# A sparse-attention stage reordered: turns, compressed softmax, scaling and query rounding

## The chip, the cores and the metric

The kernel runs on one core of a Trainium2 chip. The metric is the device time of one execution, in microseconds (us). Single-precision products are made of three passes over rounded parts: an operand x is split into x_hi (rounded to fp32r) and x_lo (the rest), and a product is x_hi·w_hi + x_hi·w_lo + x_lo·w_hi.

## The reference, cut to what matters

Two small transformer blocks run one after the other on 512 tokens of width 1024. The change touches only the sparse-attention mixer ("odd" stage), which has 16 query heads of width 64, in two groups that share keys and values:

```
q, kc, vc, ks, vs, kw, vw, gl = split(h @ w_in)            # q scaled by 64**-0.5
k_cmp, v_cmp = compress_blocks(kc), compress_blocks(vc)    # 31 blocks of 32 tokens, stride 16
for each block of 128 queries:
    s_c = q @ k_cmp - slope * dist_c          # masked
    p_c = softmax(s_c) * valid_c;  o_c = p_c @ v_cmp
    s_s = q @ ks - slope * dist               # top 16 of 8 blocks: all keys, causal
    o_s = softmax(s_s) @ vs
    s_w = q @ kw - slope * dist               # window of 512: causal as well
    o_w = softmax(s_w) @ vw
    o = g0 * o_c + g1 * o_s + g2 * o_w        # sigmoid gates per head
return o @ w_out
```

So each head has two full causal softmaxes over 512 keys (a = 0 and a = 1 below) and one small one over 31 compressed keys.

## The kernel before, in words

Eight stages follow each other: even, ffn_a, odd, ffn_b, pool, ffn_c, diff, ffn_d. Weights come in units of 128 x 1024 through SP's queue; ACT rounds each unit (`act_split`, L367), DVE forms its rest (`dve_split`, L375), and TensorE (PE) multiplies (`pe_feature`, L391 to L393, three matmuls a tile, eight tiles a projection). Every engine has its own program written in order by hand, and counts on semaphores order them between engines.

In the odd stage four key and value projections come first. DVE scales the first two (`scaled_to`, L1566), adds the position table `cmp_pos` (L1679), and PE compresses them (L1309). POOL's queue loads four tables for this at the start of the stage (L1737 to L1740), and the semaphore `cmp_loaded` counts three of them: the 2 MB `cmp_w1`, then `cmp_w2`, then `cmp_pos`. DVE waits for all three (L1672) ahead of its first `scaled_to`. PE's third projection writes the bank that this `scaled_to` reads.

Then `attention` runs over eight pairs of heads (n), z = 0, 1 within a pair, and for each pair over five steps s. `NSA_STEPS` says which softmax a and which block of 128 queries t a step holds; query block t sees 128(t+1) keys. For each step:

- PE makes the scores (`scores`, L1329), in banks 2 to 5, two steps alternating;
- DVE adds the bias and finds the least (`least`, L1582), which writes `nsa_probs`;
- ACT takes the exponential with its row sum (`exponentials`, L1467);
- DVE divides the gate by the sum (`share`, L1599 and L1601), one step later;
- POOL multiplies the probabilities by that share (`scale`, L1724);
- PE turns them by 128 x 128 transposes (`turn`, L1338), five turns for each a, in banks 1 and 6 alternately;
- ACT or DVE takes a turned bank to SBUF (`take`, L1473 and L1607);
- PE multiplies with the values into bank 7 (`first_values` L1371 and L1365, `other_values` L1365).

The compressed softmax goes beside it: scores (L1347), `take_compressed` with bias (L1613), `compressed_least`, one exponential (L1478), `compressed_share` (L1630 to L1634), `compressed_scale` on POOL (L1730, L1734), `compressed_turn` (L1355). The compressed scores and compressed turn are also "turns": they use banks 1 and 6 in the same alternation, and a turn must wait until the bank used two turns before it has been taken. `turns_at` lists which turns stand in which step; those of pair n-1 end in pair n's steps 0 to 2.

The next pair's queries are projected between the steps (`QUERY_TILES`: 2, 2, 1, 3, 0 tiles after steps 0 to 4), scaled by DVE (`scaled_to`), rounded by ACT (`round_queries`, L1460), and their rest formed by DVE (`low_queries`, L1570).

The order of one step on an engine is fixed by its `attention`. On PE: all turns of the step, then its scores, then values of pair n-1, then query tiles. On DVE: `share` of the step before, (in step 2) `compressed_share`, (in step 4) `scaled_to` of the next queries, then the takes, (in step 4) `low_queries` and `low_output`, then `least`. In step 0 PE does two turns of pair n-1, then the compressed scores of pair n, then the scores; DVE does `share` of the last step of pair n-1, then the takes.

Of the kernel before, what the change touches and what calls it, by code (L numbers as in the profile page):

```python
# [145 lines left out]
cmp_loaded cmp_w1_v_loaded valid_loaded alibi_loaded0 alibi_loaded1 cmp_bias_loaded0 cmp_bias_loaded1 odd_zeroed cmp_kv_blocks key_by_act key_lo  # L146
cmp_product cmp_silu cmp_k_by_act cmp_k_lo odd_values cmp_repeated cmp_v q_hi_ready q_lo_ready
nsa_scores nsa_least nsa_exp nsa_share nsa_scaled nsa_turned nsa_taken_by_act nsa_taken_by_dve nsa_values cmp_softmax cmp_exp cmp_masked
# [1092 lines left out]
QUERY_TILES = (2, 2, 1, 3, 0)  # L1241
# [41 lines left out]
def count_turns():  # L1283
    out, order, taken = {}, [], {"act": 0, "dve": 0}
    for n in range(NSA_PAIRS + 1):
        for s in range(5):
            for key in turns_at(n, s):
                by = {"scores": "dve", "probs": "act"}.get(key[1], "act" if (key[-1] + key[1] if len(key) == 3 else 0) % 2 == 0 else "dve")
                taken[by] += 1
                before = order[-2] if len(order) > 1 else None  # L1290
                out[key] = Turn(len(order), by, taken[by], before)
                order.append(out[key])
    return out
# [9 lines left out]
def pe_odd(k, e, w):  # L1303
# [29 lines left out]
    def turn(n, a, u):  # L1333
        bank = bank_of((n, a, u))
        w.wait_ge(k.S["nsa_scaled"], 16 * n + (NSA_TILES_AFTER[2] if a == 0 else 16))
        for z, t, j, column in turn_blocks(u):
            slot, keys = NSA_PLACE[a, t]
            turned = e.transpose(bank[:, column:column + P], k.nsa_probs[:, slot, z, keys + P * j:keys + P * (j + 1)], k.ident[:, :])  # L1338
        turned.then_inc(k.S["nsa_turned"], 1)
# [47 lines left out]
    def attention():  # L1387
        for n in range(NSA_PAIRS + 1):
            queries = feature(6 + n) if n + 1 < NSA_PAIRS else iter(())
            for s in range(5):  # L1390
                for key in turns_at(n, s):
                    if key[1] == "scores":
                        compressed_scores(n)
                    elif key[1] == "probs":
                        compressed_turn(n)
                    else:
                        turn(*key)
                if n < NSA_PAIRS:
                    scores(n, s)
                if n and s < 4:  # L1400
                    (first_values if s % 2 == 0 else other_values)(n - 1, s // 2)
                for _ in range(QUERY_TILES[s]):
                    next(queries, None)
# [6 lines left out]
    w.wait_ge(k.S["cmp_loaded"], 48)  # L1410
# [41 lines left out]
def act_odd(k, e, w):  # L1452
# [38 lines left out]
    def attention():  # L1491
        for n in range(NSA_PAIRS + 1):
            queries = feature(6 + n) if n + 1 < NSA_PAIRS else iter(())
            for s in range(5):
                for key in turns_by(n, s, "act"):
                    if key[1] == "probs":
                        take_compressed(n)
                    else:
                        take(*key)
                if n < NSA_PAIRS:  # L1500
                    if s == 1:
                        compressed_exponentials(n)
                    if s == 4 and n + 1 < NSA_PAIRS:
                        round_queries(n + 1)
                    exponentials(n, s)
                for _ in range(QUERY_TILES[s]):
                    next(queries, None)
                if n and s == 3:
                    round_output(n - 1)
# [47 lines left out]
def dve_odd(k, e, w):  # L1557
# [28 lines left out]
    def share(step):  # L1586
# [10 lines left out]
        if n > 1:  # L1597
            w.wait_ge(k.S["nsa_scaled"], 16 * (n - 1))
        e.reciprocal(inv, k.nsa_stats[:, n % 2, 1, base:base + count]).then_inc(k.S["nsa_share"], 1)  # L1599
        w.wait_ge(k.S["nsa_share"], 2 * step + 1)  # L1600
        e.tensor_tensor(grid, grid, gates, MUL).then_inc(k.S["nsa_share"], 1)  # L1601

# [37 lines left out]
    def attention():  # L1640
        for n in range(NSA_PAIRS + 1):
            queries = feature(6 + n) if n + 1 < NSA_PAIRS else iter(())
            for s in range(5):
                if 0 < 5 * n + s <= 5 * NSA_PAIRS:
                    share(5 * n + s - 1)
                if n < NSA_PAIRS:
                    if s == 2:
                        compressed_share(n)
                    if s == 4 and n + 1 < NSA_PAIRS:
                        scaled_to(k.normed[:, (n + 1) % 2, :], 6 + n)  # L1650
                for key in turns_by(n, s, "dve"):
                    if key[1] == "scores":
                        take_compressed(n)
                    else:
                        take(*key)
                if s == 4:
                    if n + 1 < NSA_PAIRS:
                        low_queries(n + 1)
                    if 0 < n < NSA_PAIRS:
                        low_output(n - 1)  # L1660
                if n < NSA_PAIRS:
                    least(n, s)
                    if s == 0:
                        compressed_least(n)
                for _ in range(QUERY_TILES[s]):
# [6 lines left out]
    w.wait_ge(k.S["cmp_loaded"], 48)  # L1672
# [36 lines left out]
def pool_odd(k, e, w):  # L1709
# [8 lines left out]
    def scale(step):  # L1718
        n, s = step // 5, step % 5
        w.wait_ge(k.S["nsa_share"], 2 * (step + 1))  # L1720
        for a, t, column in NSA_STEPS[s]:
            for z in range(2):
                x = k.nsa_probs[:, s, z, column:column + P * (t + 1)]
                e.tensor_scalar(x, x, nsa_stat(k, 2, n, a, z, t), None, MUL).then_inc(k.S["nsa_scaled"], 1)  # L1724
# [12 lines left out]
    e.dma_start(k.cmp_valid[:, :, :], k.dram["cmp_valid"]).then_inc(k.S["valid_loaded"], 16)  # L1737
    e.dma_start(k.cmp_w1[:, :, :], k.dram["cmp_w1"][0]).then_inc(k.S["cmp_loaded"], 16)
    e.dma_start(k.cmp_w2[:, :, :], k.dram["cmp_w2"]).then_inc(k.S["cmp_loaded"], 16)
    e.dma_start(k.cmp_pos[:, :, :], k.dram["cmp_pos"]).then_inc(k.S["cmp_loaded"], 16)  # L1740
# [8 lines left out]
    for step in range(5 * NSA_PAIRS):  # L1749
        if step % 5 == 2:  # L1750
            compressed_scale(step // 5)
        scale(step)
# [879 lines left out]
```

## Time and profile before

| | us |
|---|---|
| median of 3 runs | 2599.76 (2597.18 to 2600.12) |
| the profiled execution's own time | 2594.54 |
| its span, first to last instruction | 2592.6 |
| PE busy in the span | 2470.1 (95%) |
| DVE, ACT, POOL busy | 1225.8, 862.5, 450.5 (47%, 33%, 17%) |
| mean granted clock of TensorE | 0.966 |

The page also divides the span into 40 slices; the odd stage, from about 716 to 1112 us, lies in slices 12 to 18 (counted from 1), and in slices 14 to 16 the granted clock is printed as 8 tenths, where it is 9 in nearly all others. Busy shares are averages over the eight stages. A granted clock of 1.00 is 2.4 GHz, 0.50 is 1.2 GHz; a window between has some of both.

### The profile page before, as it was taken

How to read it: one execution, taken by the hardware profiler on the slowest of the kernel's cores; microseconds unless marked ns; L12 is line 12 of the kernel's file. 1: busy time of each engine (PE TensorE's matmuls, PEld its weight loads, DVE VectorE, ACT ScalarE, POOL GpSimd, SP SyncE). 2: the span in 40 equal slices, each digit the busy share in tenths (PEclk: the TensorE clock that was granted, in tenths of full speed). 3: DMA queues.
4: the chain of work that ended last, by engine and by line, in shares of the span. 5: the costliest groups of instructions: out<-in, count | busy, mean ns of one | idle time of the engine just before them, and what ended most of it. 6: DMA issues, size and time to landing. Idle time of an engine off the chain costs nothing.

```text
span 2592.6 us, 28324 instructions
## 1 busy us (share of the span) xinstructions
PE 2470.1 (95%) x11428; PEld 1954.1 (75%) x11428; DVE 1225.8 (47%) x1869; ACT 862.5 (33%) x1358; POOL 450.5 (17%) x390
## 2 busy tenths in 40 slices
PE   8989999999997888999999989999999989999998
PEld 6878788888885555688888878888877767888886
DVE  5743444333334454443333355554346775555522
ACT  5323332222244444332222342222234444322221
POOL 1210011110014555211110131110011221111100
PEclk9999999999988888999999989999999999999999
DMA  4122122233241110122223212322222111223222
GB/s 145 53 70 73 49 98 90 90 96 97 92 149 35 37 37 19 49 95 91 91 96 103 95 48 96 98 92 92 93 89 73 41 33 59 90 96 98 88 95 69
DMA packets 60034, 207.46 MB, mean 80 GB/s; under 512 B 7968, under 2 KB 8224, under 8 KB 59520
## 3 DMA queue, kind: packets, MB, share of 16 engines
q1 hardware_dynamic: 57456, 193.37, 22.9%
q0 software_dynamic: 2448, 12.29, 1.4%
q8 instruction: 90, 1.47, 0.2%
q14 instruction: 40, 0.33, 0.0%
HBM read 203.53 MB, written 2.10 MB: 79 GB/s over the span
## 4 chain that ended last, share of the span: by engine, by line
PE 85%; DVE 5%; POOL 3%; ACT 3%; issue 2%; DMA 1%; POOLq 0%; SPq 0%; DVEq 0%; ACTq 0%
PE bank L391 23%; PE bank L392 23%; PE bank L393 23%; PE bank L441 1%; POOL nsa_probs L1724 1%; PE bank L443 1%; PE bank L442 1%; ACT nsa_probs L1467 1%; POOL square_sum L509 1%; PE bank L1329 1%; PE bank L1365 1%; PE bank L1985 1%; PE bank L2003 1%; PE bank L1309 1%; PE bank L1347 1%
## 5 line engine op out<-in xcount | busy, mean ns | idle before, releaser
L391 PE MATMUL bank<-x_hi,weight_hi 128*128 128x512 f32 x1824 | 749.0, 411 | 19.0 <-DVE x_lo L633 9.0
L392 PE MATMUL bank<-x_hi,weight_lo 128*128 128x512 f32 x1824 | 728.9, 400 | 0.0
L393 PE MATMUL bank<-x_lo,weight_hi 128*128 128x512 f32 x1824 | 728.1, 399 | 0.0
L375 DVE TENSOR_TENSOR weight_lo<-weight_raw,weight_hi 128x1024 fp32r<-128x1024 f32 (+3 forms) x372 | 461.6, 1242 | 537.5 <-ACT weight_hi L367 537.2
L367 ACT ACTIVATE weight_hi<-weight_raw 128x1024 fp32r<-128x1024 f32 (+3 forms) x372 | 381.1, 1025 | 455.6 <-PE bank L393 396.8
L391 PEld LDWEIGHTS bank<-x_hi,weight_hi 128*128 128x128 f32 x1824 | 347.9, 191 | 132.6 <-issue 41.3
L393 PEld LDWEIGHTS bank<-x_lo,weight_hi 128*128 128x128 f32 x1824 | 347.3, 190 | 84.8
L392 PEld LDWEIGHTS bank<-x_hi,weight_lo 128*128 128x128 f32 x1824 | 348.4, 191 | 80.6 <-issue 3.1
L509 POOL TENSOR_TENSOR square_sum<-square_sum,square 128x512 f32<-128x512 f32 x55 | 80.6, 1465 | 650.4 <-ACT square L500 648.7
L1724 POOL TENSOR_SCALAR nsa_probs<-nsa_probs,nsa_stats 128x384 f32<-128x384 f32 (+3 forms) x128 | 136.7, 1085 | 145.1 <-DVE nsa_stats L1601 145.1
L1467 ACT ACTIVATE nsa_probs<-nsa_probs,nsa_stats 128x384 f32<-128x384 f32 (+3 forms) x128 | 70.5, 551 | 88.7 <-DVE nsa_stats L1582 88.7
L611 DVE TENSOR_TENSOR residual<-residual,bank 128x512 f32<-128x512 f32 x56 | 38.5, 687 | 103.7 <-PE bank L393 103.7
L583 ACT ACTIVATE x_hi<-residual,norm_gain 128x512 fp32r<-128x512 f32 x40 | 28.9, 724 | 148.1 <-DVE residual L611 148.1
L392 PE MATMUL bank<-ffn_a_h_hi,weight_lo 128*128 128x512 f32 x176 | 69.5, 395 | 0.0
L392 PE MATMUL bank<-ffn_c_h_hi,weight_lo 128*128 128x512 f32 x176 | 69.5, 395 | 0.0
L392 PE MATMUL bank<-ffn_d_h_hi,weight_lo 128*128 128x512 f32 x176 | 69.5, 395 | 0.0
L391 PE MATMUL bank<-ffn_a_h_hi,weight_hi 128*128 128x512 f32 x176 | 69.5, 395 | 0.0
L391 PE MATMUL bank<-ffn_b_h_hi,weight_hi 128*128 128x512 f32 x176 | 69.5, 395 | 0.0
L391 PE MATMUL bank<-ffn_c_h_hi,weight_hi 128*128 128x512 f32 x176 | 69.5, 395 | 0.0
L391 PE MATMUL bank<-ffn_d_h_hi,weight_hi 128*128 128x512 f32 x176 | 69.5, 395 | 0.0
L393 PE MATMUL bank<-ffn_a_h_lo,weight_hi 128*128 128x512 f32 x176 | 69.5, 395 | 0.0
L393 PE MATMUL bank<-ffn_c_h_lo,weight_hi 128*128 128x512 f32 x176 | 69.5, 395 | 0.0
(371 smaller groups left out, 3575.7 us busy)
## 6 DMA issues: line engine op xcount, KB each, us to landing
weight_raw<-in_weights SPq DMA_DIRECT2D x332, 512.0 KB, 3.5
weight_raw<-in_weights SPq DMA_DIRECT2D x32, 384.0 KB, 3.1
cmp_w<-in_cmp_w POOLq DMA_DIRECT2D x2, 2048.0 KB, 8.5
nsa_bias<-in_alibi POOLq DMA_DIRECT2D x8, 512.0 KB, 3.9
residual<-in_x SPq DMA_DIRECT2D x8, 256.0 KB, 5.6
out<-weight_raw SPq DMA_DIRECT2D x6, 256.0 KB, 2.1
weight_raw<-in_weights SPq DMA_DIRECT2D x4, 304.0 KB, 2.7
ret_decay<-in_ret_decay POOLq DMA_DIRECT2D x1, 1024.0 KB, 5.2
```

The costliest lines, as they stand in the source:

```text
L367: e.activation(k.w_hi[u % SLOTS][:, 0:n * c], k.raw[:, u % SLOTS, 0:n * c], ACT.Copy).then_inc(k.S["weight_hi_ready"], 1)
L375: e.tensor_tensor(k.w_lo[u % SLOTS][:, 0:n * c], k.raw[:, u % SLOTS, 0:n * c], k.w_hi[u % SLOTS][:, 0:n * c].bitcast(F32), SUB).then_inc(k ...
L391: e.matmul(bank, hi[:, i, :], x_hi[:, at, :], start=(at == 0), stop=False)
L392: e.matmul(bank, lo[:, i, :], x_hi[:, at, :], start=False, stop=False)
L393: product = e.matmul(bank, hi[:, i, :], x_lo[:, at, :], start=False, stop=(at == p.tiles - 1))
L441: e.matmul(out, k.x_hi[:, at + i, rows], hi[:, i, :], start=(at + i == 0), stop=False)
L442: e.matmul(out, k.x_hi[:, at + i, rows], lo[:, i, :], start=False, stop=False)
L509: e.tensor_tensor(k.square_sum[:, :], k.square_sum[:, :], k.square[:, n % 2, :], ADD).then_inc(k.S["squares_summed"], 1)
L583: e.activation(k.x_hi[:, n, :], k.residual[:, n, :], ACT.Copy, scale=x_gain(k, after, n)).then_inc(k.S["x_hi_ready"], 1)
L611: e.tensor_tensor(k.residual[:, n, :], k.residual[:, n, :], k.bank[p.bank][:, :], ADD).then_inc(k.S["bank_read"], 1)
L1467: e.activation(x, x, ACT.Exp, bias=nsa_stat(k, 0, n, a, z, t), scale=-1.0, accum_out=nsa_stat(k, 1, n, a, z, t)).then_inc(k.S["nsa_exp"], 1)
L1724: e.tensor_scalar(x, x, nsa_stat(k, 2, n, a, z, t), None, MUL).then_inc(k.S["nsa_scaled"], 1)
```

## The change

It edits only the order of work in the odd stage, which engine does some of it, and the semaphores that go with it.

- Start of the stage: POOL's queue loads `cmp_pos` first, with a semaphore of its own, and DVE waits for that alone; PE waits for `cmp_w1` and `cmp_w2`; `cmp_valid` comes last.
- PE, step 0: the compressed scores move from ahead of the scores to behind `first_values`. In steps 2 and 4 the third turn moves behind the scores. Query tiles: 2, 2, 2, 2, 0.
- DVE, each step: the takes come first, then `share`, so that a take no longer stands behind a wait for ACT's exponentials. `low_queries` moves to the front of step 4, `scaled_to` of the next queries to the end of step 3, `take_compressed` behind `least` of step 0.
- Scaling: steps 2 and 4 (four tiles each: 4 x 256 columns; 2 x 384 and 2 x 128 columns) are scaled by DVE right behind `share`, the others by POOL. PE waits for a count of each.
- ACT: `round_queries` moves from ahead of the exponentials of step 4 to behind those of step 3.
- Takes: ACT takes turns 0, 2 and 4 of both a, DVE turns 1 and 3. Before, for a = 1, it was the other way round; so one take of a pair goes from DVE to ACT.
- POOL: `compressed_scale` stands ahead of the scaling of step 1 instead of step 2.

```diff
-QUERY_TILES = (2, 2, 1, 3, 0)
+QUERY_TILES = (2, 2, 2, 2, 0)
+SCALED_BY_DVE = (2, 4)
...
-                by = {"scores": "dve", "probs": "act"}.get(key[1], "act" if (key[-1] + key[1] if len(key) == 3 else 0) % 2 == 0 else "dve")
+                by = {"scores": "dve", "probs": "act"}.get(key[1], "dve" if key[-1] in (1, 3) else "act")
... # PE
     def turn(n, a, u):
         bank = bank_of((n, a, u))
-        w.wait_ge(k.S["nsa_scaled"], 16 * n + (NSA_TILES_AFTER[2] if a == 0 else 16))
+        w.wait_ge(k.S["nsa_scaled_by_pool"], 8 * n + (6 if a == 0 else 8))
+        w.wait_ge(k.S["nsa_scaled_by_dve"], 8 * n + (4 if a == 0 else 8))
...
-                for key in turns_at(n, s):
-                    if key[1] == "scores":
-                        compressed_scores(n)
-                    elif key[1] == "probs":
+                turns, ahead = turns_at(n, s), 2 if s in (2, 4) else 3
+                for key in turns[:ahead]:
+                    if key[1] == "probs":
                         compressed_turn(n)
-                    else:
+                    elif key[1] != "scores":
                         turn(*key)
                 if n < NSA_PAIRS:
                     scores(n, s)
+                for key in turns[ahead:]:
+                    turn(*key)
                 if n and s < 4:
                     (first_values if s % 2 == 0 else other_values)(n - 1, s // 2)
+                if s == 0 and n < NSA_PAIRS:
+                    compressed_scores(n)
                 for _ in range(QUERY_TILES[s]):
                     next(queries, None)
...
-    w.wait_ge(k.S["cmp_loaded"], 48)
+    w.wait_ge(k.S["cmp_loaded"], 32)
... # ACT
                     if s == 1:
                         compressed_exponentials(n)
-                    if s == 4 and n + 1 < NSA_PAIRS:
+                    exponentials(n, s)
+                    if s == 3 and n + 1 < NSA_PAIRS:
                         round_queries(n + 1)
-                    exponentials(n, s)
... # DVE
         e.tensor_tensor(grid, grid, gates, MUL).then_inc(k.S["nsa_share"], 1)
+        if s in SCALED_BY_DVE:
+            w.wait_ge(k.S["nsa_share"], 2 * step + 2)
+            for a, t, column in NSA_STEPS[s]:
+                for z in range(2):
+                    x = k.nsa_probs[:, s, z, column:column + P * (t + 1)]
+                    e.tensor_scalar(x, x, nsa_stat(k, 2, n, a, z, t), None, MUL).then_inc(k.S["nsa_scaled_by_dve"], 1)
...
+                if s == 4 and n + 1 < NSA_PAIRS:
+                    low_queries(n + 1)
+                for key in turns_by(n, s, "dve"):
+                    if key[1] != "scores":
+                        take(*key)
                 if 0 < 5 * n + s <= 5 * NSA_PAIRS:
                     share(5 * n + s - 1)
-                if n < NSA_PAIRS:
-                    if s == 2:
-                        compressed_share(n)
-                    if s == 4 and n + 1 < NSA_PAIRS:
-                        scaled_to(k.normed[:, (n + 1) % 2, :], 6 + n)
-                for key in turns_by(n, s, "dve"):
-                    if key[1] == "scores":
-                        take_compressed(n)
-                    else:
-                        take(*key)
-                if s == 4:
-                    if n + 1 < NSA_PAIRS:
-                        low_queries(n + 1)
-                    if 0 < n < NSA_PAIRS:
-                        low_output(n - 1)
+                if s == 2 and n < NSA_PAIRS:
+                    compressed_share(n)
+                if s == 4 and 0 < n < NSA_PAIRS:
+                    low_output(n - 1)
                 if n < NSA_PAIRS:
                     least(n, s)
                     if s == 0:
+                        take_compressed(n)
                         compressed_least(n)
+                    if s == 3 and n + 1 < NSA_PAIRS:
+                        scaled_to(k.normed[:, (n + 1) % 2, :], 6 + n)
...
-    w.wait_ge(k.S["cmp_loaded"], 48)
+    w.wait_ge(k.S["cmp_pos_loaded"], 16)
... # POOL
-    e.dma_start(k.cmp_valid[:, :, :], k.dram["cmp_valid"]).then_inc(k.S["valid_loaded"], 16)
+    e.dma_start(k.cmp_pos[:, :, :], k.dram["cmp_pos"]).then_inc(k.S["cmp_pos_loaded"], 16)
     e.dma_start(k.cmp_w1[:, :, :], k.dram["cmp_w1"][0]).then_inc(k.S["cmp_loaded"], 16)
     e.dma_start(k.cmp_w2[:, :, :], k.dram["cmp_w2"]).then_inc(k.S["cmp_loaded"], 16)
-    e.dma_start(k.cmp_pos[:, :, :], k.dram["cmp_pos"]).then_inc(k.S["cmp_loaded"], 16)
+    e.dma_start(k.cmp_valid[:, :, :], k.dram["cmp_valid"]).then_inc(k.S["valid_loaded"], 16)
...
-        if step % 5 == 2:
+        if step % 5 == 1:
             compressed_scale(step // 5)
-        scale(step)
+        if step % 5 not in SCALED_BY_DVE:
+            scale(step)
```

## Rows read from the trace of the kernel before

**Rows 1.** The waits of PE, odd stage (engine line <- releaser: us in total, times, longest):
```profile
PE bank L1347 <- DVE nsa_turned L1607: 28.1, 7, 4.1
PE bank L1355 <- POOL nsa_cmp_probs L1734: 8.3, 8, 5.5
PE bank L1338 <- DVE nsa_turned L1607: 6.3, 8, 2.1
PE bank L1338 <- POOL nsa_probs L1724: 3.9, 1, 3.9
```

**Rows 2.** Windows of one pair: us, busy (x) of PE, PEld, DVE, ACT, POOL, clock, DMA:
```profile
884.85:918.85 34.00, 28.64 (x162) 18.98 (x162) 16.90 (x57) 14.99 (x42) 19.71 (x21) 0.85 0.11 36
884.85:894.65 9.80, 9.80 (x29) 5.94 (x30) 3.95 (x10) 2.47 (x5) 4.95 (x7) 0.50 0.21 68
894.65:914.75 20.10, 18.84 (x135) 13.04 (x133) 10.18 (x36) 9.97 (x28) 14.20 (x14) 0.99 0.09 27
```

**Rows 3.** Timeline of PE: start us, us, instruction, [idle before it, releaser]:
```profile
820.04 0.79 PE L1329 MATMUL bank<-nsa_k_hi,nsa_q_hi 64*128 64x512 f32 x2
...
912.65 0.44 PE L1329 MATMUL bank<-nsa_k_hi,nsa_q_hi 64*128 64x384 f32 x2
...
913.66 1.09 PE L1338 MATMUL bank<-ident,nsa_probs 128*128 128x128 f32 x8
918.85 0.42 PE L1347 MATMUL bank<-nsa_k_cmp_hi,nsa_q_hi 128*128 128x64 f32 x1 [4.10 <-DVE nsa_turned L1607]
...
1023.54 0.79 PE L1329 MATMUL bank<-nsa_k_hi,nsa_q_hi 64*128 64x512 f32 x2
```

**Rows 4.** Timeline of DVE, the end of the same pair:
```profile
917.82 0.18 DVE L1599 RECIPROCAL nsa_stats<-nsa_stats 128x4 f32<-128x4 f32 x1 [1.24 <-ACT nsa_probs L1467]
```

**Rows 5.** Timeline of three engines at the start of the stage:
```profile
726.76 0.60 ACT L553 ACTIVATE scale_rows<-bank 128x512 f32<-128x512 f32 x1 [3.85 <-PE bank L546]
730.27 0.69 DVE L1566 TENSOR_TENSOR cmp_kv<-bank,scale_rows 128x512 f32<-128x512 f32 x1 [6.10 <-DMA cmp_pos<-in_cmp_pos]
731.02 0.70 PE L391 MATMUL bank<-x_hi,weight_hi 128*128 128x512 f32 x1 [2.90 <-DVE cmp_kv L1566]
734.08 0.62 PE L392 MATMUL bank<-x_hi,weight_lo 128*128 128x512 f32 x1
```

**Rows 6.** Groups by line and form: xcount | busy us, mean ns | idle before:
```profile
L1607 DVE COPY nsa_turned<-bank 128x512 f32<-128x512 f32 x40 | 27.6, 690 | 30.9 <-PE bank L1338 30.9
L1566 DVE TENSOR_TENSOR normed<-bank,scale_rows 128x512 f32<-128x512 f32 x7 | 4.8, 692 | 6.9 <-PE bank L393 6.9
L1460 ACT ACTIVATE nsa_q_hi<-normed 128x512 fp32r<-128x512 f32 x7 | 4.4, 622 | 0.0
L1473 ACT ACTIVATE nsa_turned<-bank 128x512 f32<-128x512 f32 x40 | 23.7, 593 | 58.8 <-PE bank L1338 58.8
L1724 POOL TENSOR_SCALAR nsa_probs<-nsa_probs,nsa_stats 128x384 f32<-128x384 f32 x32 | 39.5, 1245 | 61.0 <-DVE nsa_stats L1601 61.0
L2161 DVE TENSOR_SCALAR diff_probs<-diff_probs,inv_freq 128x512 f32<-128x512 f32 x1 | 0.5, 480 | 0.0
```

**Rows 7.** Timeline, DVE beside POOL in two places:
```profile
93.76 2.38 POOL L1214 TENSOR_TENSOR hgrn_k_dec<-hgrn_k,hgrn_diff_and_q_dec 128x1024 f32<-128x1024 f32 x1 [6.24 <-PE bank L787]
94.42 2.81 DVE L375 TENSOR_TENSOR weight_lo<-weight_raw,weight_hi 128x1024 fp32r<-128x1024 f32 x1 [3.02 <-ACT weight_hi L367]
...
1035.32 1.25 POOL L1724 TENSOR_SCALAR nsa_probs<-nsa_probs,nsa_stats 128x384 f32<-128x384 f32 x1 [4.25 <-DVE nsa_stats L1601]
1035.83 0.17 DVE L1634 TENSOR_TENSOR nsa_cmp_stats<-nsa_cmp_stats,nsa_gates 128x8 f32<-128x8 f32 x1
```

**Rows 8.** Timeline of PE in the diff stage:
```profile
2079.82 0.50 PE L1985 MATMUL bank<-diff_qk_hi 64*128 64x512 f32 x2 [1.13 <-DVE diff_qk_lo L2207]
...
2087.61 0.50 PE L1985 MATMUL bank<-diff_qk_hi 64*128 64x512 f32 x1 [1.46 <-ACT diff_probs L2092]
...
2090.30 0.63 PE L392 MATMUL bank<-x_hi,weight_lo 128*128 128x512 f32 x1
```

More of the change, by code:

```diff
@@ L145 @@
 level_mask_loaded ret_decay_loaded subln_gain_ready
-cmp_loaded cmp_w1_v_loaded valid_loaded alibi_loaded0 alibi_loaded1 cmp_bias_loaded0 cmp_bias_loaded1 odd_zeroed cmp_kv_blocks key_by_act key_lo
+cmp_pos_loaded cmp_loaded cmp_w1_v_loaded valid_loaded alibi_loaded0 alibi_loaded1 cmp_bias_loaded0 cmp_bias_loaded1 odd_zeroed cmp_kv_blocks key_by_act key_lo
 cmp_product cmp_silu cmp_k_by_act cmp_k_lo odd_values cmp_repeated cmp_v q_hi_ready q_lo_ready
-nsa_scores nsa_least nsa_exp nsa_share nsa_scaled nsa_turned nsa_taken_by_act nsa_taken_by_dve nsa_values cmp_softmax cmp_exp cmp_masked
+nsa_scores nsa_least nsa_exp nsa_share nsa_scaled_by_pool nsa_scaled_by_dve nsa_turned nsa_taken_by_act nsa_taken_by_dve nsa_values cmp_softmax cmp_exp cmp_masked
 attn_scores attn_exp attn_turned turn_by_act attn_values out_turned
@@ L1597, in share @@
         if n > 1:
-            w.wait_ge(k.S["nsa_scaled"], 16 * (n - 1))
+            w.wait_ge(k.S["nsa_scaled_by_pool"], 8 * (n - 1))
         e.reciprocal(inv, k.nsa_stats[:, n % 2, 1, base:base + count]).then_inc(k.S["nsa_share"], 1)
@@ L1723, in scale @@
                 x = k.nsa_probs[:, s, z, column:column + P * (t + 1)]
-                e.tensor_scalar(x, x, nsa_stat(k, 2, n, a, z, t), None, MUL).then_inc(k.S["nsa_scaled"], 1)
+                e.tensor_scalar(x, x, nsa_stat(k, 2, n, a, z, t), None, MUL).then_inc(k.S["nsa_scaled_by_pool"], 1)
     def compressed_scale(n):
```

## The prediction

> **What bounds the kernel now.** I read the waits of TensorE (PE) over the odd stage first, because PE is busy in nearly the whole span and only its idle time and its clock can give anything back. One wait stands out: the compressed scores (L1347) wait seven times for a take by DVE (L1607), 28.1 us in all, up to 4.1 us each; the compressed turn, the turns and one wait for POOL's scaling are far behind it [rows 1]. Then the windows of one pair, cut where this wait ends. The pair takes 34.00 us, PE is busy 28.64 of them. In the first 9.80 us PE is busy throughout at a granted clock of 0.50, which is the level of 1.2 GHz; in the next 20.10 us the clock is 0.99 and PE is busy 18.84 [rows 2]. So at the full level (2.4 GHz) the pair holds 18.84 + 9.80/2 = 23.7 us of PE work. The other 10.3 us are 5.4 us of idle time and 4.9 us lost to the lower level. The timeline shows that the one follows the other: PE ends its turns, sits idle for 4.10 us, and starts again at 918.85, as it did at 884.85, where the window starts that shows the half level [rows 2, 3]. DVE's timeline says why the take is so late: at 917.82 DVE has waited 1.24 us for ACT's exponentials of the last step, because `share` stands ahead of the take in its order [rows 4]. PE's two turns began at 913.66 [rows 3] and were done long before. The scores of pairs 1 and 7 begin at 820.04 and 1023.54 [rows 3], so six whole periods take 203.5 us, 33.92 us each. The start of the stage has a stall of its own: DVE waits 6.10 us for the load of `cmp_pos`, PE 2.90 us behind it, and PE's first matmuls afterwards run at the half level [rows 5].
>
> **The change part by part.**
>
> *Start.* DVE's first `scaled_to` needs its bank, the row scales and `cmp_pos`. The row scales are there at 726.76 + 0.60 = 727.36; with `cmp_pos` first in its queue the 0.69 us instruction can end at 728.1, where PE now stops (731.02 less 2.90). The stall goes, and with it the half level between 731.02 and 734.08 + 0.62 = 734.7, which costs 3.7/2 = 1.8 us [rows 5]. Together 4.7; I take 4.6. What is late next is `cmp_w1`, which PE needs two projections later; the load that landed last was done by 730.27 [rows 5], so it is hidden. If the early load lands late after all, at most these 4.6 us are lost.
>
> *A period.* The take that frees the compressed scores' bank now stands ahead of `share`, and PE does scores and first values before it needs that bank. So the 4.1 us wait goes. What is late next? I follow the loop that the new order makes around step 4. Let PE issue the last query tile of step 3 at time 0. Its result is there at about 0.2 (estimate). DVE scales the queries (0.69), ACT rounds them (0.62), ACT rounds the output of the pair before (as wide as a take: 0.59), and only then takes the first turn of step 4 (0.59) [rows 6]. That ends at 2.7 with 0.05 for each hand-over. PE meanwhile does two turns (8 transposes, about 1.0) and the scores of step 4 (912.65 to 913.66, 1.0) [rows 3], ready at 2.0. The third turn of step 4 needs the bank of the first, so PE waits about 0.85 us. Two turns later it needs ACT's next take, which costs another 0.25. So the loop leaves 1.1 us of idle time in two pieces. Queued behind the waiting turn on PE is the whole next pair; DVE has `low_queries`, a take (0.69 each) and `share` to do meanwhile.
>
> Elsewhere in the pair the engines have room. DVE gets eight scalings and loses one take. The nearest row for a scaling is a DVE multiplication of 512 columns by a scalar of a tile, 0.48 us [rows 6]; mine have 128 to 384 columns, so a row of four costs at most 1.9 us and, by columns alone, at least 0.96; I take 1.25 for each of the two rows, nearer to the short end because a fixed part remains. DVE's busy time is then 16.90 + 2.5 - 0.7 = 18.7 us, ACT's 14.99 + 0.6 = 15.6, and POOL falls well below 19.71 [rows 2]; all are under 23.7. In-order waits between them are bounded by nothing and by the idle time of the undisturbed stretch, 20.10 - 18.84 = 1.3 us [rows 2]; I take 0.4, since the compressed turn and the third turn of step 2 now have more work of PE ahead of them. A period becomes 23.7 + 1.1 + 0.4 = 25.2 us. Six periods give 6 x (33.92 - 25.2) = 52.3 us. This supposes that PE's clock stays at the full level.
>
> *First pair.* It has one wait of 5.5 us for POOL's compressed probabilities and a first take wait of 28.1 - 6 x 4.1 = 3.5 us [rows 1]. The second goes. The first becomes shorter by the scaling of step 1 that no longer stands ahead (not of the whole chain behind it); I take 7 us for both, with bounds of 3.5 and 9.
>
> *Last pair and the end.* PE waits 3.9 us for POOL's last row [rows 1]; DVE's row takes 1.25 where POOL's four tiles with 1.25 us for each wide one [rows 6] take three times as long, so about 2.4 us go. The longest wait for a DVE take, 2.1 [rows 1], shrinks by 1.7, and the half level that follows the seventh stall costs some 3.8 us behind 1023.54. Less new waits I take 7, with bounds of 2 and 9.
>
> *DVE beside POOL.* DVE's row of step 2 comes while POOL scales step 1. Here a row of the profile pulls each way. A DVE subtraction of two tiles issued at 94.42 while POOL multiplied until 96.14 ended at 97.23, 1.09 us after POOL's end: it was held. A short DVE multiplication of two tiles issued inside one of POOL's scalings (1035.32 to 1036.57) took 0.17 us: it was not [rows 7]. I take the second, since it stands beside the very instruction that matters. If each of the four were held by one POOL instruction (1.25 us, rows 6) the row would end 2 us or more later. About 1.1 us of that is free (DVE waits for PE's query tiles then), the rest lengthens the loop to 2 us of idle time. The Trainium skill, page "SBUF — State Buffer", section "Who interferes with whom", says that a DVE multiplication by a scalar in a two-port mode and a GpSimd instruction exclude each other for a whole instruction. By that rule the second rival below would be the forecast; the row of 0.17 us is not of that kind, so no row here decides it.
>
> *Sum.* 4.6 + 52.3 + 7 + 7 = 70.9 us. The profiled execution took 2594.54 us, so its like would take 2523.6. The median of the runs is 2599.76, 5.2 above it; as the result is compared with that median, I predict 2529 us.
>
> **The rivals.**
>
> *The stall shrinks, but the clock still falls in each pair.* An idle time of 1.13 us left the full level alone in the diff stage, one of 1.46 us was followed by the half level at 2090.30 (0.63 us a matmul), with turns in between [rows 8]. My loop leaves 1.1 us, and 2.0 if POOL holds DVE, both among short transposes. Then a period is 25.2 + 0.9 + 4.9 = 31.0, six give 17.5, the first pair 5, the end 3, the start 4.6: 30 us, 2570. For it: the gap lies between the two rows. Against: the 0.85 and 0.25 are apart.
>
> *The wait moves and nothing is gained.* The compressed turn now stands at the start of step 3; if POOL's two compressed instructions are later than PE there by some 4 us in each pair, as in the first one now (5.5 of 8.3 us, rows 1), the half level stays too, the period is the old one and only the start is left: 2595. Against: seven of the eight such waits share 2.8 us.
>
> *Slower: DVE becomes the bound.* If each of the eight scalings is held for one POOL instruction of 1.25 us, DVE's chain grows by 10 us, PE idles for that, and the clock falls: 25.2 + 10 + 4.9 = 40.1 us a period, 6 x 6.2 = 37 more, 3 at the end, less 4.6: 2635. It decides from a period above 33.92, that is from 3.8 us of held time with the clock down. Against: step 4's row comes when POOL has nothing left but loads to issue.
>
> **How the numbers follow.** Forecast 60%, with its own range of 2515 (no waits at all in a period, and the upper bounds of the two ends) to 2545 (a wait of 2.5 us in each period, clock up, lower bounds). Clock still falling 30%, wait moved 5%, slower 5%. The range that leaves out two tenths reaches over most of the second case: 2515 to 2574. A measurement of this kernel tells 0.2%, about 5 us, from no change. Faster by more: 0.90; within: 0.05; slower: 0.05.
>
> **What would show it.** In PE's waits the line of L1347 behind DVE's take is gone, and the longest is a turn behind ACT's take, some 0.85 us, eight times. The windows of a pair show a clock above 0.95. DVE's scalings take 0.25 to 0.45 us; means near 1 us would show POOL holding them. PE's third projection starts without a gap near 728. The forecast is wrong if a window of 10 us at 0.50 remains in each pair, or if scores begin more than 27 us apart.

## The result, and the profile after

The changed kernel takes 2513.76 us (median of 4 runs, 2511.80 to 2517.66), the kernel before 2599.78; the ratio is 0.9673, interval 0.9656 to 0.9690. That is 86.0 us less. The forecast was 70.8 us less, and the time lies 15.2 us under the forecast and 1.2 us under the low end of the range. The profiled execution took 2511.80 us with a span of 2509.8, and PE's mean granted clock is 0.983, where it was 0.966.

The waits of PE in the odd stage of the changed kernel (us in total, times, longest), to be read against [rows 1]:

```profile
PE bank L1341 <- ACT nsa_turned L1479: 6.0, 16, 0.5
PE bank L1331 <- DVE nsa_v_cmp L1713: 2.7, 1, 2.7
PE bank L1358 <- POOL nsa_cmp_probs L1743: 1.9, 2, 1.0
PE bank L1341 <- POOL nsa_probs L1733: 1.5, 2, 0.7
PE bank L1341 <- DVE nsa_probs L1613: 0.9, 1, 0.9
```

The 28.1 us behind DVE's take are gone, and of the 8.3 us for the compressed probabilities 1.9 are left. What is left in a pair is a turn behind ACT's take, 0.55 and 0.25 us.

The windows of the changed kernel (us, busy and count of PE, PEld, DVE, ACT, POOL, clock, DMA), of a whole pair, of the entry into attention and of the end; the first answers to [rows 2]:

```profile
853.15:877.53 24.38, 23.58 (x164) 16.25 (x163) 18.65 (x65) 15.43 (x44) 12.68 (x13) 1.00 0.15 49
781.86:791.66 9.80, 9.80 (x38) 7.74 (x39) 4.86 (x13) 3.19 (x7) 2.57 (x2) 0.50 0.15 53
950.67:981.16 30.49, 26.69 (x193) 16.02 (x192) 19.99 (x76) 17.70 (x53) 13.18 (x12) 1.00 0.00 1
```

A pair takes 24.38 us instead of 34.00, PE works 23.58 of them, and the clock is 1.00 throughout. Within attention the half level remains in one place, behind the second compression and the stall of 2.72 us in front of pair 0.

PE's timeline at the borders of the stage, first of the kernel before (start, us, instruction, idle time before it and its releaser):

```profile
714.38 0.40 PE L391 MATMUL bank<-x_hi,weight_hi 128*128 128x512 f32 x1
...
790.24 0.27 PE L1347 MATMUL bank<-nsa_k_cmp_hi,nsa_q_hi 128*128 128x64 f32 x1 [2.72 <-DVE nsa_v_cmp L1704]
...
818.54 0.30 PE L1347 MATMUL bank<-nsa_k_cmp_hi,nsa_q_hi 128*128 128x64 f32 x1 [3.49 <-DVE nsa_turned L1607]
...
1064.00 0.50 PE L391 MATMUL bank<-odd_o_hi,weight_hi 128*128 128x512 f32 x1
```

and of the changed kernel:

```profile
713.54 0.40 PE L391 MATMUL bank<-x_hi,weight_hi 128*128 128x512 f32 x1
...
781.86 0.80 PE L1331 MATMUL bank<-nsa_k_hi,nsa_q_hi 64*128 64x512 f32 x2 [2.72 <-DVE nsa_v_cmp L1713]
...
804.37 0.49 PE L1331 MATMUL bank<-nsa_k_hi,nsa_q_hi 64*128 64x512 f32 x2
...
875.60 1.09 PE L1341 MATMUL bank<-ident,nsa_probs 128*128 128x128 f32 x8 [0.55 <-ACT nsa_turned L1479]
876.94 0.66 PE L1341 MATMUL bank<-ident,nsa_probs 128*128 128x128 f32 x4 [0.25 <-ACT nsa_turned L1479]
...
950.67 0.50 PE L1331 MATMUL bank<-nsa_k_hi,nsa_q_hi 64*128 64x512 f32 x2
...
981.16 0.50 PE L391 MATMUL bank<-odd_o_hi,weight_hi 128*128 128x512 f32 x1
```

With 1021.03 for the last stall of the kernel before ([rows 3] have the scores behind it, at 1023.54), the borders give this account. The borders lie ahead of the compressed scores in the kernel before and ahead of the scores in the changed one, so that each part holds the same work in both.

| part | before, us | after, us | saved | forecast |
|---|---|---|---|---|
| stage start to the first work of pair 0 | 75.86 | 68.32 | 7.5 | 4.6 |
| pair 0 | 28.30 | 22.51 | 5.8 | 7 |
| pairs 1 to 6, six periods | 202.49 | 146.30 | 56.2 | 52.3 |
| pair 7 and the end | 42.97 | 30.49 | 12.5 | 7 |
| sum | 349.62 | 267.62 | 82.0 | 70.9 |

The two profiled executions differ by 82.7 us. The other 3.3 us of the 86.0 come from their place among the runs: that of before was 5.2 under its median, that of after is 2.0 under.

DVE's and POOL's timeline in the changed kernel answers to [rows 4] and [rows 7]:

```profile
853.68 0.69 DVE L1619 COPY nsa_turned<-bank 128x512 f32<-128x512 f32 x1
855.01 0.18 DVE L1605 RECIPROCAL nsa_stats<-nsa_stats 128x4 f32<-128x4 f32 x1 [0.65 <-ACT nsa_probs L1473]
...
869.51 1.63 DVE L1613 TENSOR_SCALAR nsa_probs<-nsa_probs,nsa_stats 128x256 f32<-128x256 f32 x4
...
868.05 3.81 POOL L1733 TENSOR_SCALAR nsa_probs<-nsa_probs,nsa_stats 128x384 f32<-128x384 f32 x4
```

The take (853.68) now comes ahead of the wait for the exponentials (855.01). The four scalings of step 2 take 1.63 us together while POOL scales step 1.

### The profile page after: what moved, and what is told of

It reads as the page before. It is cut to its first block, busy times and chain, and to the rows that moved or that the text cites. A ratio compares the mean times of both kernels' runs of the same rounds, so it can differ in the third digit from the quotient of the medians.

```text
span 2509.8 us, 28339 instructions
## 1 busy us (share of the span) xinstructions
PE 2427.8 (97%) x11428; PEld 1930.8 (77%) x11428; DVE 1240.0 (49%) x1925; ACT 867.0 (35%) x1366; POOL 394.0 (16%) x326
## 4 chain that ended last, share of the span: by engine, by line
PE 88%; DVE 5%; ACT 3%; issue 2%; POOL 2%; DMA 0%; POOLq 0%; DVEq 0%; SPq 0%; ACTq 0%
PE bank L391 24%; PE bank L393 24%; PE bank L392 24%; PE bank L441 1%; PE bank L442 1%; PE bank L443 1%; PE bank L1368 1%; POOL square_sum L509 1%; PE bank L1995 1%; PE bank L1331 1%; PE bank L1341 1%; PE bank L2013 1%; PE bank L1311 1%; DVE hgrn_diff_and_q_dec L1050 1%; ACT nsa_probs L1473 1%
## 5 line engine op out<-in xcount | busy, mean ns | idle before, releaser
L1733 POOL TENSOR_SCALAR nsa_probs<-nsa_probs,nsa_stats 128x512 f32<-128x512 f32 (+2 forms) x64 | 80.2, 1264 | 112.5 <-DVE nsa_stats L1607 112.5
L1473 ACT ACTIVATE nsa_probs<-nsa_probs,nsa_stats 128x384 f32<-128x384 f32 (+3 forms) x128 | 70.8, 555 | 53.0 <-DVE nsa_stats L1588 52.0
```

Source lines behind the costliest of these rows:

```text
L1473: e.activation(x, x, ACT.Exp, bias=nsa_stat(k, 0, n, a, z, t), scale=-1.0, accum_out=nsa_stat(k, 1, n, a, z, t)).then_inc(k.S["nsa_exp"], 1)
```

## The experiments

Each median stands beside that of the kernel before on the same chip. "Behind the changed kernel" is the difference of the ratios times 2600 us.

### The start alone (e1), on the kernel before

```diff
-    w.wait_ge(k.S["cmp_loaded"], 48)            # DVE
+    w.wait_ge(k.S["cmp_pos_loaded"], 16)        # and cmp_pos first in POOL's queue
...
```

> The kernel before with the edit at the start of the stage alone (cmp_pos first in POOL's queue, with its own semaphore). In the changed kernel 4.3 us were saved up to the first compress matmul (25.2 us after the stage's first projection, 29.5 before), and 2.0 us more between there and the first scores, where the mean granted clock of the compress stretch was 0.80 instead of 0.72. Theory: both come from this edit alone, since nothing else was changed in those 70 us; 6.3 us less, 2593.5 us, and the compress stretch shows 0.80 again. Rival: only the stall goes and the clock of the compress stretch varies by itself: 0.72 there and 4.3 us less, 2595.5 us. Everything behind the first scores stays: the seven waits of 4 us and a period of 33.9 us.

Measured: 2590.97 against 2596.44, ratio 0.9981 (0.9971 to 0.9990), some 5 us less. PE's timeline in e1 at the first work of pair 0, at that of pair 1 and at the end of the stage:

```profile
782.07 0.39 PE L1347 MATMUL bank<-nsa_k_cmp_hi,nsa_q_hi 128*128 128x64 f32 x1 [2.72 <-DVE nsa_v_cmp L1704]
...
813.35 0.42 PE L1347 MATMUL bank<-nsa_k_cmp_hi,nsa_q_hi 128*128 128x64 f32 x1 [3.50 <-DVE nsa_turned L1607]
...
1060.05 0.50 PE L391 MATMUL bank<-odd_o_hi,weight_hi 128*128 128x512 f32 x1
```

The stage starts at 713.79, so the first part takes 68.28 us, as in the changed kernel, and the window of the first compression shows a clock of 0.80 again. For this part the theory holds, and the whole 7.5 us come from this edit. They don't stay a gain: the second compression is shorter (8.35 us instead of 10.70), but pair 0 now begins at the half level (0.39 us a matmul, where the row at 790.24 has 0.27). It takes 31.28 us instead of 28.30, the six periods take 1.2 us more, and the whole stage 346.26 us instead of 349.62: 3.4 us less. The time alone can't tell theory and rival apart.

### The order alone (e2), and compressed_scale with it (e7), on the kernel before

```diff
-                    if key[1] == "scores":        # PE
-                        compressed_scores(n)
...
                     (first_values if s % 2 == 0 else other_values)(n - 1, s // 2)
+                if s == 0 and n < NSA_PAIRS:
+                    compressed_scores(n)
...
+                for key in turns_by(n, s, "dve"):  # DVE; take_compressed behind least
+                    if key[1] != "scores":
+                        take(*key)
                 if 0 < 5 * n + s <= 5 * NSA_PAIRS:
                     share(5 * n + s - 1)
...
-        if step % 5 == 2:                         # POOL, in e7 only
+        if step % 5 == 1:
             compressed_scale(step // 5)
```

> The kernel before with the order alone changed: the takes stand ahead of share on DVE, the compressed scores behind the first values on PE, take_compressed behind least of step 0. All scaling stays on POOL, and the queries stay where they were. Theory: the take behind share was the cause, so the seven waits of 4 us and the half clock behind them go, the period falls from 33.9 to 25 to 27 us, the clock in it is above 0.95, and the time is 2540 to 2555 us. Rival: POOL's scaling (19.7 us of each pair) stands right behind, and PE waits for it by 2 us or more in each pair, the clock falls as before: a period of 31 to 33 us and 2575 to 2595 us.

Measured: 2585.55 against 2596.44, ratio 0.9957 (0.9942 to 0.9972). Only 11 us. The waits of PE in e2:

```profile
PE bank L1355 <- POOL nsa_cmp_probs L1733: 29.7, 8, 4.6
PE bank L1338 <- POOL nsa_probs L1723: 17.4, 8, 3.9
```

The wait of the compressed scores behind the take is gone, and 29.7 us at the compressed turn and 17.4 us for POOL's scaling stand in its place. The period is 32.2 us. The rival was right.

> The kernel with the order alone changed (e2), and compressed_scale ahead of the scaling of step 1 on POOL. In e2 PE waited 29.7 us in 8 for the compressed probabilities and 17.4 us in 8 for POOL's scaling. Theory: the place of compressed_scale in POOL's queue is what kept the stall in e2, so the first wait goes, and what is left is POOL's scaling ahead of the turns, as in e3 (26.0 us in 10, a period of 27.5 us): 2560 us, within 8, which is e3 and the start of the stage. Rival: POOL as a whole is behind in e2, and moving one piece in its queue only moves the wait to the turns: 2575 to 2586 us.

Measured: 2577.41 against 2595.84, ratio 0.9919 (0.9900 to 0.9939). The waits of PE in e7:

```profile
PE bank L1338 <- POOL nsa_probs L1723: 32.8, 15, 4.2
PE bank L1355 <- POOL nsa_cmp_probs L1733: 7.4, 8, 2.1
```

The compressed turn is released, and the turns wait for POOL 32.8 us instead of 17.4. The rival again: POOL as a whole is late, and this move within its queue mostly moves the wait (29.7 and 17.4 us became 7.4 and 32.8).

### One edit undone: scaling on POOL (e3), on DVE for one step only (e10, e11)

```diff
-SCALED_BY_DVE = (2, 4)
+SCALED_BY_DVE = ()          # e3;  (2,) in e10,  (4,) in e11
```

> The changed kernel with all five rows of scaling on POOL. In the changed kernel POOL ends the scaling of step 1 at 871.86 and PE begins the first turn of step 4 at 873.01. Four tiles of 256 columns on POOL, at about 0.96 us each (estimate between 0.64 for 128 and 1.29 for 384 columns), would end at 875.7, so the theory expects PE to wait about 2.7 us there in each pair. With the clock at the full level that is some 2.3 us a period more than 24.4 (the waits of 0.55 and 0.25 are partly covered by it), 2530 us; with the half level behind each wait, as the waits of 4 us had it, 31 us a period and 2565 us. I take the second. Rival: DVE's share in the scaling was not needed, POOL keeps up: 2514 us within 5, no wait for POOL above 1 us after the first pair.

Measured: 2549.97 against 2596.44, ratio 0.9820 (0.9805 to 0.9835), 38 us behind the changed kernel. The waits of PE in e3:

```profile
PE bank L1340 <- POOL nsa_probs L1732: 26.0, 10, 4.2
```

The wait is where the theory put it, in front of the first turn of step 4, 2.15 us. But the half level behind it is short and the period is 27.5 us, not 31; the median lies between the two times that the theory named.

> The changed kernel with DVE scaling step 2 alone; step 4's row is back on POOL. In e3, with both rows on POOL, PE waited 26.0 us in 10, mostly 2.15 us at the first turn of step 4, which needs step 2's row. Theory: the row of step 2 is the one that matters in a period, since PE wants it 3.5 us after share; step 4's row has until 858.76, and four tiles on POOL from 855.4 would end at 859.1: a wait of 0.4 us, a period of 24.8 us, and 2 to 4 us at the end, where the last row stands on the path; 2519 us. Rival: the two rows share the loss of e3 evenly: 2532 us.

Measured: 2536.68 against 2597.29, ratio 0.9763 (0.9746 to 0.9780), 23 us behind. The theory (2519) fell. The rival's 2532 us is nearer, but the rows do not share the loss: with e11, below, the two lose 49 us one by one, and 38 together. First POOL's row in the kernel before, then DVE's, POOL's and PE's timeline in one pair of e10:

```profile
884.29 3.63 POOL L1724 TENSOR_SCALAR nsa_probs<-nsa_probs,nsa_stats 128x384 f32<-128x384 f32 x4 [5.05 <-DVE nsa_stats L1601]
```

```profile
863.26 1.22 DVE L375 TENSOR_TENSOR weight_lo<-weight_raw,weight_hi 128x1024 fp32r<-128x1024 f32 x1
...
860.01 4.85 POOL L1733 TENSOR_SCALAR nsa_probs<-nsa_probs,nsa_stats 128x384 f32<-128x384 f32 x4 [0.49 <-DVE nsa_stats L1607]
...
865.01 1.06 PE L1341 MATMUL bank<-ident,nsa_probs 128*128 128x128 f32 x8 [1.56 <-POOL nsa_probs L1733]
```

POOL's row of step 4 takes 4.85 us, where the kernel before took 3.63 for the same four tiles. The line of that scaling, over the same stretch (ns min/median/max), shows where:

```profile
L1733 POOL TENSOR_SCALAR nsa_probs<-nsa_probs,nsa_stats x5: 604/1245/1833, 858.0 to 863.0; 128x384 f32<-128x384 f32 x2, 128x128 f32<-128x128 f32 x2, 128x512 f32<-128x512 f32 x1
```

The longest, 1.83 us, is the last of the four, a tile of 128 columns; the other took 0.60. It runs beside DVE's subtraction of two tiles at 863.26. PE waits 1.56 us for it, and the pair has no half level:

```profile
857.68:883.85 26.17, 23.82 (x163) 16.20 (x162) 17.47 (x61) 15.60 (x44) 17.51 (x17) 1.00 0.13 46
```

A period of 26.17 makes 11 us; the end of the stage, 40.2 us from the last pair's scores to the output projection instead of 30.5, makes 10 more. There PE waits 1.99 and 3.46 us for POOL, and the clock falls behind both.

> The changed kernel with DVE scaling step 4 alone; step 2's row is back on POOL, behind compressed_scale and the row of step 1. Theory: the wait of 2.15 us at the first turn of step 4 is there in each pair as in e3, a period of 27.4 us, 18 to 25 us more than with both rows on DVE: 2535 us. Rival: most of e3's loss came from step 4's row and the end of the stage: 2520 us or less.

Measured: 2538.40 against 2597.29, ratio 0.9773 (0.9756 to 0.9789), 26 us behind, about what the theory had (18 to 25). A pair of e11, with a wait of 2.18 us:

```profile
865.68:893.36 27.68, 25.25 (x165) 17.49 (x164) 17.27 (x61) 15.60 (x44) 15.94 (x17) 0.94 0.14 44
```

### One edit undone: the take (e5), compressed_scale (e6), the queries (e4)

```diff
+                if 0 < 5 * n + s <= 5 * NSA_PAIRS:          # DVE, e5
+                    share(5 * n + s - 1)
                 for key in turns_by(n, s, "dve"):
                     if key[1] != "scores":
                         take(*key)
-                if 0 < 5 * n + s <= 5 * NSA_PAIRS:
-                    share(5 * n + s - 1)
...
-        if step % 5 == 1:                                   # POOL
+        if step % 5 == 2:                                   # e6
             compressed_scale(step // 5)
...
-QUERY_TILES = (2, 2, 2, 2, 0)
+QUERY_TILES = (2, 2, 1, 3, 0)   # e4, with scaled_to, round_queries and low_queries in step 4
```

> The changed kernel with share (and the scaling by DVE that follows it) ahead of the takes again. In step 0 the exponentials of the last step end at 854.98; share and four scalings take 1.8 us and the take 0.69, so the bank that the compressed scores want at 855.9 would be free at 857.5: a wait of 1.6 us in each pair, where the kernel before had 4.1 because its compressed scores stood ahead of the scores. Theory: the place of the take decides, a period of 26.0 us if the clock holds (2526 us) or 30.9 us if it falls (2560 us). Rival: moving the compressed scores behind the first values was enough by itself, and the take may stand behind share: 2514 us within 5, no wait of PE for a DVE take above 0.5 us.

Measured: 2537.39 against 2596.44, ratio 0.9772 (0.9757 to 0.9786), 26 us behind. The wait of PE in e5, and two neighbouring pairs of it:

```profile
PE bank L1350 <- DVE nsa_turned L1619: 8.7, 7, 1.3
```

```profile
807.44:833.12 25.68, 23.89 (x163) 16.25 (x162) 18.70 (x63) 15.26 (x44) 12.96 (x13) 1.00 0.15 48
833.12:860.41 27.29, 25.44 (x163) 17.53 (x162) 18.95 (x65) 15.57 (x44) 12.69 (x13) 0.94 0.14 44
```

The place of the take behind `share` and its four scalings decides, as the theory had it: a wait of 1.3 us; the median lies between the theory's two times. The wait costs 1.3 us in the first of the two pairs, and 2.9 in the second, where the clock falls for some 4 us.

> The changed kernel with compressed_scale behind the scaling of step 1 again, where POOL has nothing of step 2 to scale. There the scaling of step 1 would run from 865.8 to 869.6 and the two compressed instructions to 871.0, and PE wants them at 868.6. Theory: PE waits 2.4 us at the compressed turn in each pair; the period becomes 26.8 us with the clock up and up to 31 with it down; since 1.3 us of idle time in e5 cost 2.7 a period in all, I take 28.5: 2540 us. Rival: with DVE scaling two rows POOL has room, the place does not matter: 2514 us within 5.

Measured: 2540.01 against 2595.84, ratio 0.9785 (0.9770 to 0.9799), 29 us behind: the theory. The wait of PE at the compressed turn in e6, and two neighbouring pairs, each with a wait of 2.25 us:

```profile
PE bank L1358 <- POOL nsa_cmp_probs L1743: 21.0, 8, 3.8
```

```profile
808.78:835.56 26.78, 23.73 (x163) 16.18 (x162) 18.54 (x61) 15.09 (x42) 12.54 (x13) 1.00 0.15 46
835.56:863.78 28.22, 25.18 (x165) 16.79 (x164) 18.90 (x65) 15.47 (x44) 12.64 (x13) 0.94 0.13 43
```

> The changed kernel with the next queries late again: tiles 2, 2, 1, 3, 0, scaled by DVE in step 4 behind share, rounded by ACT behind the takes of step 4 (low_queries follows scaled_to on DVE). Theory: rounding the queries ahead of the takes of step 4 is what leaves 0.55 us of idle time in each period, so this wait goes, and low_queries still ends about when PE wants it (877.2 against 877.5 in the pair read): a period of 24.0 us, 2511 us. Rival: the early queries are needed, PE waits for low_queries at the scores of step 0 by 1 us or more: a period of 25.5 us or more, 2521 us or more.

Measured: 2524.55 against 2595.84, ratio 0.9724 (0.9709 to 0.9738), 13 us behind: the rival. The wait of PE for the queries in e4:

```profile
PE bank L1331 <- DVE nsa_q_lo L1576: 7.3, 7, 1.1
```

The wait of 0.55 us goes as I expected, but in each period PE waits 1.05 us for `low_queries` instead and 0.27 for another take, and its own work is 23.9 us instead of 23.58. The period is 25.5 us: late queries cost 1.1 us more than early ones.

### Further on from the changed kernel (e9, e12, e13)

```diff
+                    if n and key[1:] == (0, 0):             # ACT, e9: behind the first take of step 4
+                        round_output(n - 1)
-                turns, ahead = turns_at(n, s), 2 if s in (2, 4) else 3
+                turns, ahead = turns_at(n, s), 1 if n and s == 0 else 2 if s in (2, 4) else 3
...
-    queries = feature(5)                                    # PE, e12
-    for _ in range(KT // 2):
-        next(queries)
+    run(feature(5))
     compress(1)
-    run(queries)
...
                     compressed_scores(n)
+                    if n == 0:
+                        compressed_values()                 # the second matmul of that compression
```

> The changed kernel with its last two waits in a period attacked: ACT rounds the output of the pair before behind its first take of step 4 instead of ahead of it, and in step 0 PE puts the scores between its two turns. Theory: the waits of 0.55 and 0.25 us go, the period is 23.6 us (the PE work in it), and the time is 7 x 0.8 = 6 us less: 2508 us. Rival: the loop through scaled_to and round_queries is as late without round_output, or the scores in front of the turn delay a take that something else needs: the waits move, 2514 us within 2.

Measured: 2512.50 against 2595.84, ratio 0.9677 (0.9661 to 0.9693): no difference from the changed kernel. A pair of e9:

```profile
853.74:877.95 24.21, 23.97 (x164) 16.19 (x164) 18.37 (x65) 15.36 (x43) 12.82 (x13) 1.00 0.16 50
```

The idle time shrank from 0.80 to 0.24 us, but PE's own work grew from 23.58 to 23.97. In the changed kernel the three turns run as eight transposes in 1.09 us and four in 0.66, in e9 as three times four in 0.66: 0.23 us more, and the values behind the lone turn take 1.12 instead of 1.02. The six periods still gain 1.2 us together, and pair 7 and the end lose 1.0 of it (31.46 us instead of 30.49).

> The changed kernel with another entry into attention: all eight tiles of pair 0's queries are projected ahead of the second compression (four of them stood behind it), and the second matmul of that compression stands behind pair 0's first scores, so that scaling, rounding and the rest of the queries lie beside the compression. In the changed kernel PE waits 2.72 us there and works at the half level for 9.8 us behind the wait. Theory: the wait goes and the half level behind the compression lasts 3 to 4 us, as it does behind the first compression (3.2 us): 2.7 + 3 = 6 us less, 2508 us. Rival: the compression itself is what pulls the clock down, so the half level is merely moved onto the scores, and only the wait goes: 2511 us.

Measured: 2510.06 against 2597.29, ratio 0.9666 (0.9651 to 0.9680). The windows of the second compression and of the work behind it in e12:

```profile
770.29:780.88 10.59, 10.59 (x67) 10.52 (x65) 2.61 (x3) 3.02 (x4) 0.00 (x0) 0.66 0.16 51
780.88:790.40 9.52, 9.52 (x39) 7.25 (x38) 5.01 (x15) 4.36 (x8) 1.31 (x1) 0.50 0.07 18
```

PE has no idle time here, the wait of 2.72 us is gone, and the half level lasts 9.5 us all the same, behind a compression with PE busy throughout. The rival holds; the 2 us that are left are inside the interval.

> The edits of e9 and of e12 together on the changed kernel. In e9 the two waits of a period went from 0.80 to 0.19 us, but the period only from 24.38 to 24.2 and the time not at all beyond its interval. Theory: the two gains add, 1.4 us of e9 and 6 of e12: 2506 us. Rival: e9's order gains nothing and this is e12 again: 2508 us, or 2511 if the half level is merely moved.

Measured: 2512.37 against 2597.29, ratio 0.9673 (0.9658 to 0.9687): nothing on top. No version tried is clearly faster than the changed kernel.

## Why the prediction was right or wrong

**The period: right in kind, 0.8 us too long.** The clock stayed at 1.00 and the period fell to 24.38 us against 25.2. The work of 23.7 us was 23.58. The loop around step 4 left 0.55 + 0.25 instead of 0.85 + 0.25, at the places named, and the 0.4 us of other waits did not come. DVE's two rows took 1.43 and 1.63 us, longer than the 1.25 that I took; in the periods no wait of PE is put down to them.

**The step that failed: "Last pair and the end".** I took 7 us with an upper bound of 9, and 12.5 were saved. The term counted the waits and one half level of 3.8 us. The windows of the kernel before show three of them (and the first compression, for the next point):

```profile
743.91:753.50 9.59, 9.59 (x66) 9.59 (x64) 2.77 (x4) 5.13 (x8) 0.00 (x0) 0.72 0.18 55
1021.03:1064.00 42.97, 35.79 (x192) 20.96 (x192) 16.54 (x57) 14.69 (x42) 21.48 (x22) 0.76 0.00 1
1021.03:1031.10 10.07, 10.07 (x34) 6.26 (x36) 3.51 (x10) 1.83 (x5) 6.17 (x6) 0.51 0.01 2
1040.40:1045.50 5.10, 5.01 (x22) 2.56 (x22) 1.72 (x7) 2.52 (x7) 3.63 (x4) 0.53 0.00 0
1055.50:1059.50 4.00, 3.99 (x20) 2.50 (x20) 0.69 (x1) 0.60 (x1) 0.00 (x0) 0.58 0.02 4
```

Behind 1021.03, 1040.40 and 1055.50 the lower level costs 10.07 x 0.49 + 5.1 x 0.47 + 4 x 0.42 = 9.0 us, where the term had 3.8. All of it is gone in the window from 950.67 to 981.16, at a clock of 1.00. The two whole windows split the 12.5 us: PE's busy time falls from 35.79 to 26.69 us, 9.1 less for the same work, and its idle time from 7.18 to 3.80, 3.4 less. The term had 2.4 + 1.7 us of waits, less the new ones: they were sized rightly, and the half level was not. With 12.5 in place of the bound of 9 the low end of the range would have been 2511.5, under the measured time. The rows were there to be read; I had looked at the clock in one pair and at the start of the stage only.

**The start and pair 0: right waits, and a half level that moved.** The part up to pair 0 shortened by 7.5 us where I took 4.6. Up to the compression it is 29.53 - 25.22 = 4.3 us, as the term had it: DVE's first `scaled_to` starts at 726.67 and PE's third projection at 727.42, without the stall of [rows 5]. The rest lies in and behind the two compressions. The first one of the changed kernel,

```profile
738.76:747.50 8.74, 8.74 (x65) 8.74 (x64) 2.76 (x4) 5.17 (x8) 0.00 (x0) 0.80 0.18 60
```

runs at a clock of 0.80 instead of 0.72, and the half level after it ends sooner. But with this edit alone, in e1, the rest comes back behind the border, where pair 0 then starts at the half level, as it does in the changed kernel: the stage is only 3.4 us shorter by the trace, and the median some 5, near the 4.6 of the term. I had not looked for such a shift. What the edit is worth within the whole change is not shown. In pair 0 PE's idle time falls from 9.3 to 2.1 us, about the 7 that I took; 5.8 are left because its work there runs longer at the half level. Both parts together saved 13.3 us against 11.6.

**The rest of the difference.** Of the 15.2 us under the forecast the end makes 5.5, the six periods 3.9, and the start and pair 0 1.7. The other 4 lie outside the table, 3.3 of them because I added 5.2 us for the distance between a profiled execution and its median, which is 2.0 in the changed kernel.

**The cause was incomplete.** The prediction read the stall as the work of `share` standing ahead of the take, and counted the scaling on DVE as a cost and the place of `compressed_scale` as a detail. e2 shows that the order alone gives 11 of the 86 us: behind the 4.1 us stood a wait of nearly the same length for POOL. Undoing one edit costs 26 (take), 29 (`compressed_scale`), 38 (scaling) and 13 us (queries), 106 together and more than the whole gain, since each alone brings a wait back. Three edits were not undone by themselves: the take that goes from DVE to ACT, the third turn behind the scores in steps 2 and 4, and the place of the compressed scores on PE; what each is worth is not shown. The rival "the wait moves", with 5%, was the truth about the edit that I held for the cause; only the rest of the change kept it from coming true.

**DVE beside POOL.** The choice of the row of 0.17 us was right: in the six periods no scaling of step 2 took over 0.58 us beside POOL, and POOL's row (868.05) took 3.81 us instead of 3.63. The rule that the Trainium skill, page "SBUF — State Buffer", section "Who interferes with whom", gives for a scaling in a two-port mode would have one of the two wait out the other; that does not show here, and no run shows whether these scalings are in such a mode. The prediction names the second rival as the one that this rule would bring; the one that prices it is the third, the slower one. The section also says that a DVE instruction with two inputs in SBUF contends with a GpSimd instruction that reads SBUF. e10 agrees: a POOL tile of 0.60 us took 1.83 beside such a subtraction, in each of the six periods. The row of 0.17 us does not: it has two inputs in SBUF as well, and neither it nor POOL's tile of 1.25 us (mean 1.245 in [rows 6]) was held.

**The clock.** The rival "the clock still falls" priced a fall at 4.9 us in each pair. e5 and e6 show that a wait of 1.3 to 2.3 us makes it fall in some pairs only, and for a loss of 1.4 to 1.6 us.

## What to carry to other kernels

A long wait that stands out may hide another of the same length: before a stall is credited to one edit, shift everything behind it by its length and see which engine is late then. Read the granted clock over the whole stretch that a change touches, its ends too, since taking idle time away gave back the lower level there as well. A cost added to an engine with room may be the very edit that takes the next wait away.

## What was not expected of the hardware

- The same idle time does not always bring the lower level. In e6 the wait of 2.25 us stands in all six periods; four of them ran at 1.00 (26.8 us), two at 0.94 (28.2 us), the work being the same. In e10 a wait of 1.56 us left all six at 26.2 us and a clock of 1.00, in e5 one of 1.20 to 1.26 us lowered it in five of six. What tells them apart stays open.
- The level also falls while PE is busy: in the first compression, 64 matmuls of 31 columns, PE is busy for 8.74 of 8.74 us and the mean clock is 0.80; in e12, with no idle time ahead of it, it is 0.66 over 10.59 us.
